# C's convolution and silus ahead of the rotary angles, and two weight splits moved, in a hybrid attention and state-space layer

### What does this kernel compute?

```python
def apply_rope(x, positions):
    ang = positions.astype(jnp.float32)[..., None] * inv_freq
    cos = jnp.cos(ang)[:, :, None, :]
    sin = jnp.sin(ang)[:, :, None, :]
    ...

def ssd_branch(xbc_raw, dt_raw, z, ...):
    xbc = jax.nn.silu(causal_depthwise_conv(xbc_raw, conv_w, conv_b))
    xs, bm, cm = split_last(xbc, (SSM_WIDTH, SSM_GROUPS * SSM_STATE, SSM_GROUPS * SSM_STATE))
    dt = jax.nn.softplus(dt_raw.astype(jnp.float32) + dt_bias.astype(jnp.float32))
    a = -jnp.exp(a_log.astype(jnp.float32))
    y = ssd_chunked(xs * dt[..., None].astype(xs.dtype), dt * a, bm, cm)
    ...

def hybrid_layer(x, c, positions, ...):
    u = x * (1.0 + scale[:, None, :]) + shift[:, None, :]
    q_lat, kv_lat, z_attn, xbc, dt_raw, z_ssm = split_last(u @ w_in, IN_SPLITS)
    o_attn = mla_branch(q_lat, kv_lat, positions, ...) * jax.nn.silu(z_attn)
    o_ssm = ssd_branch(xbc, dt_raw, z_ssm, ...)
    mixed = jnp.concatenate([o_attn, o_ssm], axis=-1) @ w_out
    return layer_norm(DEEPNORM_ALPHA * x + gate[:, None, :] * mixed, ln_g, ln_b)
```

### What was edited?

ScalarE takes C's copies and silus right behind the third squares of the latents and ahead of the sine, with four high parts among them; the time steps' exponential and logarithm stand ahead of one more high part and the last squares; one high part of the output weights stands behind the first softmax exponential. VectorE does both C convolutions before the angles, and the angles are cut in two around a latent copy.

```diff
             high(MID0 + NC)
             kv_squares(2)
             silu(2)
+            kv_squares(3)
+            c_copy(0)
+            silu(3)
+            kv_squares(4)
+            c_silu_of(0)
+            c_copy(1)
+            high(MID0 + NSPLIT)
+            high(MID0 + NSPLIT + 1)
+            c_silu_of(1)
+            high(MID0 + NSPLIT + 2)
+            high(MID0 + NSPLIT + 3)
+            kv_squares(5)
             act.wait_ge(ang_ready, 1)
             act.activation(cs[:], cs[:], ACT.Sin).then_inc(cs_ready, 1)
-            kv_squares(3)
-            silu(3)
-            for c in range(4, 6):
-                kv_squares(c)
-            high(MID0 + NSPLIT)
-            high(MID0 + NSPLIT + 1)
-            c_copy(0)
             kv_squares(6)
-            high(MID0 + NSPLIT + 2)
-            high(MID0 + NSPLIT + 3)
-            c_copy(1)
-            c_silu_of(0)
-            c_silu_of(1)
             act.preload_act_table_set("natural_log_exp_and_others")
-            high(MID0 + NSPLIT + 4)
-            kv_squares(7)
 
             act.wait_ge(dt_abs, 1)
             ch.link(act.activation(dte[:], dte[:], ACT.Exp))
             act.activation(dte[:], dte[:], ACT.Ln, bias=1.0).then_inc(dt_log, 1)
+            high(MID0 + NSPLIT + 4)
+            kv_squares(7)
...
             act.preload_act_table_set("exp_and_others")
-            for i in range(1, NSPLIT):
+            for i in range(1, NSPLIT - 1):
                 high(WO0 + i)
...
             exponentials(0)
+            high(WO0 + NSPLIT - 1)
...
             conv(3)
             kv_copy(4)
             b_tokens(1)
-            turns_of_angles()
-            reduced_angles()
-            kv_copy(5)
-            kv_copy(6)
             c_conv_of(0)
             c_conv_of(1)
+            turns_of_angles()
+            kv_copy(5)
+            reduced_angles()
+            kv_copy(6)
             kv_copy(7)
```

### Where does the old version spend its time?

The page is one execution under the profiler, slowest core; times in us unless marked ns, Lnnn a source line. Parts: engine busy times, 40 slices in busy tenths (PEclk is TensorE's granted clock), DMA queues, the critical chain, the costliest instruction groups (busy, mean ns, idle before and its releaser), DMA issues.

```text
span 328.8 us, 4683 instructions; the slowest of 8 cores (326.8 to 328.8 us)
## 1 busy us (share of the span) xinstructions
PE 316.0 (96%) x1750; PEld 272.9 (83%) x1750; DVE 228.5 (69%) x353; ACT 156.2 (48%) x271; POOL 127.4 (39%) x105
## 2 busy tenths in 40 slices
PE   8999899999999989999999999999999999999990
PEld 5977677999998878888888888889788989898970
DVE  0798898999677999886525532697795454465966
ACT  3242334752336456253486445473555272665740
POOL 1000001301057595477776565811510360738610
PEclk9999999999999999999999999999999999999996
DMA  6999997010534633455535444447399180658301
GB/s 181 325 330 308 342 320 254 4 57 2 128 106 101 186 92 103 101 132 153 131 100 130 122 129 128 113 144 258 71 263 331 57 256 16 160 186 235 125 0 64
DMA packets 21944, 51.32 MB, mean 156 GB/s; under 512 B 2465, under 2 KB 3873, under 8 KB 21666
## 3 DMA queue, kind: packets, MB, share of 16 engines
q1 hardware_dynamic: 20194, 44.91, 47.1%
q10 hardware_dynamic: 1728, 6.12, 6.1%
HBM read 50.50 MB, written 0.52 MB: 155 GB/s over the span
## 4 chain that ended last, share of the span: by engine, by line
PE 74%; DVE 12%; DMA 9%; ACT 2%; SPq 1%; issue 1%; DVEq 0%; ACTq 0%
PE banks L510 17%; PE banks L512 17%; PE banks L511 17%; DMA xin<-xt 9%; PE banks L679 3%; PE banks L545 3%; PE banks L551 2%; PE banks L552 2%; PE banks L844 2%; PE banks L665 2%; DVE cx L1395 1%; PE banks L785 1%; DVE bct L1421 1%; PE banks L763 1%; PE banks L821 1%; PE banks L820 1%
## 5 line engine op out<-in xcount | busy, mean ns | idle before, releaser
L485 POOL TENSOR_TENSOR wl<-raw,wh 128x512 fp32r<-128x512 f32 (+1 forms) x50 | 65.5, 1326 | 95.6 <-ACT wh L946 95.6
L946 ACT ACTIVATE wh<-raw 128x512 fp32r<-128x512 f32 (+1 forms) x60 | 35.2, 616 | 55.3 <-PE banks L512 27.9
L485 POOL TENSOR_TENSOR wl<-spare,wh 128x512 fp32r<-128x512 f32 (+1 forms) x25 | 33.8, 1365 | 37.5 <-ACT wh L946 37.5
L510 PE MATMUL banks<-uh,wh 128*128 128x512 f32 x96 | 38.4, 400 | 0.8 <-ACT xs L1071 0.7
L512 PE MATMUL banks<-uh,wl 128*128 128x512 f32 x96 | 37.5, 390 | 0.0
L511 PE MATMUL banks<-ul,wh 128*128 128x512 f32 x96 | 37.4, 390 | 0.0
L1395 DVE SCALAR_TENSOR_TENSOR cx<-banks,colv_sb,cx 128x1023 f32<-128x1023 f32 (+2 forms) x21 | 26.9, 1282 | 0.7
L1304 DVE CUSTOM_DVE_ANT_0 wada<-wada,crow,colv_sb 128x1024 f32<-128x1024 f32 x16 | 19.9, 1282 | 9.7 <-DMA wada<-w_ada_rows 4.9
L551 PE MATMUL banks<-ul,wh 128*128 128x512 f32 x64 | 24.9, 389 | 0.0
L552 PE MATMUL banks<-uh,wl 128*128 128x512 f32 x64 | 24.9, 389 | 0.0
L493 POOL TENSOR_TENSOR u_own<-uh,ul 128x528 f32<-128x528 f32 x2 | 3.9, 1986 | 54.0 <-DVE ul L1348 54.0
(11 more groups left out here) (264 smaller groups left out, 802.5 us busy)
## 6 DMA issues: line engine op xcount, KB each, us to landing
wada<-w_ada_rows SPq DMA_DIRECT2D x7, 1024.0 KB, 15.4
raw<-w_z SPq DMA_DIRECT2D x18, 256.0 KB, 2.9
raw<-w_out SPq DMA_DIRECT2D x16, 256.0 KB, 4.2
more<-w_out SPq DMA_DIRECT2D x16, 256.0 KB, 4.3
wgate<-w_gate ACTq DMA_DIRECT2D x8, 512.0 KB, 5.5
xin<-xt SPq DMA_DIRECT2D x7, 512.0 KB, 15.6
spare<-w_z SPq DMA_DIRECT2D x14, 256.0 KB, 2.7
raw<-w_xbc SPq DMA_DIRECT2D x9, 256.0 KB, 3.6
```

What stands on the lines that cost most here:

```text
L485: pool.tensor_tensor(lo, raw_of(b), hi.bitcast(F32), ALU.subtract).then_inc(w_split, 1)
L510: pe.matmul(dst, ah, bh, start=start, stop=False)
L946: act.activation(split_to(b)[0], raw_of(b), ACT.Copy).then_inc(w_hi, 1)
```

### How long did it take before?

| what | before |
|---|---|
| time, median of 3 (lowest to highest) | 329.96 us (329.29 to 330.71) |
| profiled execution: time / span of its slowest core | 330.54 us / 328.8 us |
| spans of the 8 cores | 326.8 to 328.8 us |
| busy: TensorE, VectorE, ScalarE, GpSimd | 316.0, 228.5, 156.2, 127.4 us |
| TensorE busy in 96 to 100 us / 116 to 120 us / 120 to 124 us | 3.90 / 3.23 / 3.82 us of 4 |
| VectorE busy in 88 to 92 us / 92 to 96 us | 0.79 / 3.58 us of 4 |
| granted TensorE clock from 64 to 316 us | 1.00 |

### Did it help?

New time over old: 0.9962, so close to no change.

Timed beside each other, the kernel takes 328.69 us (median of 12 runs) against 329.78 us before (median of 12); the ratio is 0.9962 with a 95% interval of 0.9951 to 0.9972. By the ratio the change makes the kernel faster by 0.38%, or 1.25 us; the two medians stand 1.09 us apart. One of the twelve runs after, of 341.71 us with the four cores of one die at mean clocks of 0.92 to 0.93, is slow and left out of the ratio.

What follows compares the result with a forecast made beforehand. TensorE was taken to bound the kernel, so only its waits could pay: 0.7 + 0.2 + 0.1 = 1.0 us off the profiled 329.96 us, nothing added, gives 329.0 us, range 327.9 to 330.1 us.

Steps and rivals of the forecast that it cites:

- three of its waits: TensorE's idle time before X tile 3 (0.7 us), the segment sums (0.2 us) and X tile 2 (at most 0.10 us) goes.
- about 2.4 us earlier: VectorE's copy of the last key-latent tile, and the time steps behind it, start this much sooner.
- at least 2 us: Weighting of tile 0, masking and weighting of tile 1 on VectorE come this much earlier, more than TensorE's two waits need.
- its other input, the exponential: Product of decays and time steps: chain reaches it by about 110 us or sooner, the exponential is there at 108.4 us.
- the late high part: One weight's high part moved behind the first exponential, where TensorE has no idle time: gains nothing, should cost nothing.
- No latent tile waits: Key latents on TensorE: angles split around a copy still end before the last latent tile, so no wait is added.
- The sine: Delayed on ScalarE, but wanted only after 120 us.
- The way to the other side: Late weight on ScalarE or slowed VectorE angles: TensorE waits about 1.5 us at key latents or first gate blocks, about 330.4 us.

### Why was the prediction right, and which term was too small?

**The sign, the place and the time held.** The prediction had TensorE bounding the kernel and the gain only in three of its waits, 1.0 us in all, for 329.0 us with a range of 327.9 to 330.1 us. Measured were 328.69 us and a ratio of 0.9962 (0.9951 to 0.9972), 1.25 us less. All three waits vanished in the trace. That the total came so near is in part luck: the waits were worth 1.7 us and not 1.0 us, and something that was not forecast seems to have taken about 0.4 us back. Both are told below.

**The main cause of the measured gain** is that VectorE's chain from the time steps to the inverse root of the key latents now runs ahead of a train of five GpSimd subtractions of 512 columns (low parts of weight blocks) instead of running into it. The root's twelve operations took 7.5 us (104.80 to 112.33 us) before and 2.4 us (100.55 to 102.93 us) after. With that the weighting of tile 1, on which TensorE waited before X tile 3, is no longer late, and TensorE's stretch from the first Z block to X tile 3 shrank from 24.96 to 23.24 us on the profiled core. Two runs show it from both sides. With the whole change in place but the root held back until the train starts, the stretch took 25.0 us on all cores, and the kernel took 330.21 us against 329.88 us (ratio 0.9996; its interval, 0.9962 to 1.0030, is wide, so here the stretch decides). With the old order and only the train's subtractions cut to 64 of 512 columns, the wait before X tile 3 went and the kernel was faster by 0.41% (ratio 0.9959, 0.9945 to 0.9972). Of the 1.72 us, the 0.28 us up to X tile 2 hang on the early copy of the last latent tile alone: they stayed gained in the first of these two runs and, on four of the eight cores, were not gained in the second. What the change contributes to the rest is the head start of 3.0 us with which the root passes the train, and the pause of 2.83 us that it opens on GpSimd ahead of the train. The product of decays and time steps does not read the root's result; it only stands behind the root in VectorE's written order. A kernel with that order turned round was not run.

**The step that was argued wrongly though its number came out:** the prediction shifted the whole chain stiffly, "about 2.4 us earlier", and from that "at least 2 us" for all behind it. The latent copy did move by 2.4 us, but the root's start moved by 3.0 us, its end by 8.2 us, and the product of decays and time steps by 5.0 us against TensorE's own progress. The prediction had the chain reach the product behind its other input, the exponential; in the trace the chain is there 3.22 us ahead of it, and the exponential sets the product's start. A stiff shift would also have let the time steps' exponential, moved ahead by itself, remove most of the wait; it started the chain 0.8 us earlier and the kernel took 329.88 us against 329.75 us (ratio 1.0012, 0.9985 to 1.0038). The prediction read the length of the chain from the profile and did not ask why operations on 8 elements took 1.2 us.

**The term that was mis-sized is TensorE's waits, 1.0 us.** They cost 1.72 us on the profiled core, 1.8 to 1.9 us on five others and 1.15 us on two. The list of waits shows the idle time from the modelled end of the matmul before; a stop costs more. TensorE's timeline before, at the stop (the last one is 0.73 us in the list):

```profile
118.72 0.50 PE L629 MATMUL banks<-gd_h,ones 128*128 128x512 f32 x1 [0.22 <-DVE bct L1497]
119.06 0.39 PE L630 MATMUL banks<-gd_l,ones 128*128 128x512 f32 x1
120.18 0.47 PE L510 MATMUL banks<-uh,wh 128*128 128x512 f32 x1 [0.73 <-ACT xs L1071]
```

and after, where nothing stops:

```profile
116.70 0.47 PE L629 MATMUL banks<-gd_h,ones 128*128 128x512 f32 x1
117.01 0.39 PE L630 MATMUL banks<-gd_l,ones 128*128 128x512 f32 x1
117.24 0.40 PE L510 MATMUL banks<-uh,wh 128*128 128x512 f32 x1
```

From start to start the last pair is 1.12 us before and 0.23 us after: 0.89 us for a wait listed as 0.73 us, and the matmul behind the first and the last stop takes 0.07 us more until the next. The waits listed as 0.10 and 0.22 us cost 0.27 and 0.46 us in the same way.

**Where the rest of it went.** The part in front of the output weights by itself brought 0.50% (ratio 0.9950, 0.9933 to 0.9967), about 1.65 us, which is what those waits cost. The whole change shows 0.38%. The intervals overlap, so this difference is not certain; what the trace of the whole change shows is a stretch of reduced TensorE clock on cores 6 and 7, 6.5 us of it, in the products of the scores ahead of the first transposes. Windows of core 7 (PE, PEld, VectorE, ScalarE, GpSimd busy, clock, DMA share, GB/s):

```profile
222.00:232.00 10.00, 10.00 (x68) 8.83 (x67) 6.38 (x9) 6.23 (x12) 3.09 (x3) 1.00 0.70 248
232.00:240.00 8.00, 8.00 (x32) 6.29 (x31) 7.07 (x19) 4.45 (x9) 3.66 (x3) 0.86 0.85 265
240.00:260.00 20.00, 20.00 (x128) 17.94 (x127) 11.03 (x23) 7.96 (x14) 1.75 (x2) 1.00 0.51 147
```

TensorE was busy without a break ahead of it, as before the change, where the stretch from 232 to 240 us stood at 1.00. It cost core 7 0.83 us (88.73 to 89.56 us to the last matmul), and in this profile core 7 is the slowest, with a span 0.2 us above that of core 0. In five of the eleven runs behind the ratio core 6 or 7 was the slowest, by 0.2 to 1.1 us over all others: enough to be the missing 0.4 us, but no proof of it. Over its runs, cores 6 and 7 have mean clocks of 0.987 to 0.991, the two lowest in most of them; in the runs of the other kernels they are mostly 0.990 to 0.995. The run that had both C's convolution moved and the late high part, without the time steps forward, showed no such stretch, nor did the late high part alone. The whole change with the root held back showed none either, and no mean clock under 0.990 in its ten runs; nor did the profile of the kernel before. Whether the change brings it, the chip on which it was timed, or only the two together is open.

**What the prediction said of the rest held.** No latent tile waits: they take 34.79 us on the profiled core against 34.80 us. The sine, 93.07 us now, is read only at 120.95 us. The late high part by itself changed nothing (ratio 1.0005, 0.9995 to 1.0016). The way to the other side, a late weight or slowed angles, did not come: GpSimd's subtractions did lengthen single operations of the angles, one of 0.43 us to 1.23 us, and the hole was wide enough. The 1.5 us that the prediction set for that case had no row behind it, and added to 329.0 us it gives 330.5 us, not 330.4 us.

### What carries over to other kernels?

When an operation on a handful of elements takes as long as another engine's whole instruction, look at that engine before moving anything: the chain's length depends on where it falls, so a head start can bring nothing (0.8 us of the time steps alone) or more than itself (3.0 us at the root's start became 8.2 us at its end). Ask of a move what it will run beside in its new place. And read the cost of a TensorE stop from start to start of its matmuls, since the listed idle time was smaller than the cost in all three stops here.

### What did the runs show of the hardware?

VectorE and GpSimd do not overlap in this chain: beside the train, an operation of VectorE on 128x8 elements lasts as long as one GpSimd subtraction of 128x512 elements (1.15 to 1.30 us on the profiled cores, against 0.17 us alone); with GpSimd's at 128x64 elements it lasts at most 0.33 us on any core. The Trainium skill, page "SBUF — State Buffer", section "Who interferes with whom", gives as the rule an exclusive lock on a port pair shared by the two engines, held for the whole instruction, for VectorE operations with two SBUF inputs or in a two-port mode. These traces agree in that the wait went with the length of GpSimd's instruction, and that an operation with two tensor inputs (L1379 before) stood. One with a single input (L1376) stood alike; by that rule it ran in a two-port mode, which no row shows.

After the change the granted clock fell to 0.81 on two cores for 6.5 us (0.81 from 236 to 240 us on core 7) while the other six stayed at 1.00; that is neither full speed, 2.4 GHz, nor half of it, and matmuls of 512 columns that follow each other every 0.23 us did so every 0.26 us. The Trainium skill, page "TensorE: Matmul & The Clock Gate", section "Seeing it yourself", tells of a current limit that holds a whole die at 13/16 of the clock once three of its cores run dense matmuls, and advises to budget with that. The level agrees with the 0.81 here. The rest does not, in the profiled executions: before the change all eight cores ran dense matmuls at a mean clock of 0.991 to 0.994 over the whole span, and after it only two cores of a die fell, and came back under the same load. A whole die near that level stands on record too: in one execution of the kernel before, of 370.45 us, the four cores of one die have mean clocks of 0.82 to 0.83. For this kernel the measurement decides: most of its executions show mean clocks of about 0.99 on every core.
